# Dilated attention: four score units moved into the last value panel, the first gate panel's products moved into the last heads

## The edit

Four of the twelve units of scores leave `dil`: units 0 and 1 now stand ahead of the last value panel, units 2 and 3 between its two halves. VectorE masks them there, and ScalarE takes the first pair's exponentials there, ahead of evacuating that panel. In `dil` TensorE makes unit 4 before it waits for that evacuation.

The three passes of the first gate panel move into `dil`: one after the values of slot 4, one after the turning of slot 6, one after the values of slot 6. They write `bank[2]`, which the scores no longer use by then. ScalarE splits the second gate panel after the last pair's exponentials, and VectorE does so ahead of the last outputs. `dil_end` and the operands made of its result come one gate panel later.

```diff
             for i in range(3):
-                e = wide(w, base + 3072 + 2 * i * PC, ready, av[:, :, 2 * i * PC:2 * (i + 1) * PC])["n"]
+                if i == 2:
+                    step("dil_first", units=(0, 1))
+                e = wide(w, base + 3072 + 2 * i * PC, ready, av[:, :, 2 * i * PC:2 * (i + 1) * PC],
+                         (lambda: step("dil_first", units=(2, 3))) if i == 2 else None)["n"]
...
                 r = panel(w[:, :, 10752 + i * PC:10752 + (i + 1) * PC], KD, PC, "A", u_op, [], by="act",
-                          evac=("gate_bias", act_t[:, i % 2, :], "b_gate_2", 2 * i, i))
+                          evac=("gate_bias", act_t[:, i % 2, :], "b_gate_2", 2 * i, i), in_dil=i == 0)
                 step("gate_ya", i=i, evac=r["n"])
-                if i == 0:
+                if i == 1:
                     step("dil_end")
-                if i == 1:
+                if i == 2:
                     rs = [operand(...) for j in range(2)]
...
 # TensorE
+            def dil_first(r):
+                pe.wait_ge(sem("dil_turn_copied"), 12)
+                pe.wait_ge(sem("ya_ready"), 1)
+                for i in r["units"]:
+                    scores(i)
             def dil(r):
+                gate = panels[r["panel"]]
+                def gate_part(part):
+                    if part == 0:
+                        pe.wait_ge(sem("dil_masked"), 12)
+                        pe.wait_ge(sem("w_hi_ready"), gate["p"] + 1)
+                    for b in range(4):
+                        last = col_part(gate, part, b, part == 2 and b == 3)
+                    if part == 2:
+                        last.then_inc(sem("panel_used"), 1)
...
-                for i in range(5):
-                    scores(i)
+                scores(4)
+                pe.wait_ge(sem("act_evac"), r["evac"])
                 for p in range(DIL_S // 2):
                     turn(2 * p)
                     if 3 * p + 5 < n_units:
                         scores(3 * p + 5)
+                    if p == 3:
+                        gate_part(1)
                     turn(2 * p + 1)
                     values(2 * p)
                     for i in (3 * p + 6, 3 * p + 7):
                         if i < n_units:
                             scores(i)
+                    if p >= 2:
+                        gate_part(2 * (p - 2))
                     values(2 * p + 1)
...
 # ScalarE
+            def dil_first(r):
+                if r["units"] == (2, 3):
+                    weights(0)
+                    weights(1)
             def dil(r):
                 for p in range(DIL_S // 2):
-                    weights(2 * p)
-                    weights(2 * p + 1)
+                    if p:
+                        weights(2 * p)
+                        weights(2 * p + 1)
+                    if p == 3:
+                        split_hi_to(r["panel"] + 1)
                     turned(2 * p)
                     turned(2 * p + 1)
...
 # VectorE: the body of the unit loop is now dil_unit(i), as it was
+            def dil_first(r):
+                dve.wait_ge(sem("dmask_loaded"), 16)
+                for i in r["units"]:
+                    dil_unit(i)
             def dil(r):
-                for p in range(DIL_S // 2):
...
+                for i in range(4, 3 * DIL_S // 2):
+                    dil_unit(i)
+                    if i == 8:
                         outputs(0)
+                split_lo_to(r["panel"] + 1)
                 outputs(1)
```

More of the change, by code:

```diff
@@ L306, in panel, with wide @@
             return r
-        def wide(w, c0, ready, dst):
+        def wide(w, c0, ready, dst, between=None):
             nonlocal n_col, n_act
             for half in range(2):
+                if half and between:
+                    between()
                 get = (lambda kk, half=half: u_op(4 * half + kk))
@@ L704, in split_view, with col_bank @@
             return t[:, r["p"] % SPLIT_SLOTS, 0:r["kt"] * r["nc"]]
+        def col_bank(r):
+            return bank[2] if r.get("in_dil") else colb[:, r["c"] % 3, :]
         def col_bank_free(eng, n):
@@ L893, in col_part @@
                     for m in range(max(r["nc"] // P, 1)):
-                        o, m_ = colb[:, r["c"] % 3, T * m:T * m + T], slice(P * m, P * m + P)
+                        o, m_ = col_bank(r)[:, T * m:T * m + T], slice(P * m, P * m + P)
                         pair = (w[:, kk, m_], xo) if r["kind"] == "A" else (xo[:, m_], w[:, kk, :])
@@ L909, in gemm @@
                 p = r["p"]
+                if r.get("in_dil"):
+                    return
                 late = ("u_ready", "op_ready")
@@ L1303, in dil_turn, with scores @@
                 last.then_inc(sem("dil_turned"), 1)
-            def dil(r):
[L1306 to L1320, removed]
+            def scores(i):
+                pair, u = i // 3, i % 3
+                if i >= 2:
+                    pe.wait_ge(sem("dil_masked"), i - 1)
+                for j, g, at, n, _ in dil_units[u]:
+                    t = 4 * g + pair
+                    for par in range(2):
+                        last = mm(dil_banks[i % 2][par][:, at:at + n], qt[halves[par], t, P * j:P * j + P],
+                                  kt_[halves[par], t, 0:n])
+                last.then_inc(sem("dil_scores"), 1)
+            def dil_first(r):
[3 more added lines that the diff above has]
+                    scores(i)
+            def dil(r):
+                gate = panels[r["panel"]]
[7 more added lines that the diff above has]
+                        last.then_inc(sem("panel_used"), 1)
                 def turn(a):
@@ L1370, in _ @@
                    "hg_level": hg_level, "hg_out": hg_out, "gd_chunks": gd_chunks, "gd_norm": gd_norm, "ret_scores": ret_scores,
-                   "ret_values": ret_values, "ret_norm": ret_norm, "dil_turn": dil_turn, "dil": dil,
+                   "ret_values": ret_values, "ret_norm": ret_norm, "dil_turn": dil_turn, "dil_first": dil_first, "dil": dil,
                    "dil_end": dil_end}
@@ L1451, in panel @@
                     act.wait_ge(sem("panel_used"), r["p"] + 1)
-                src = colb[:, r["c"] % 3, :]
+                src = col_bank(r)
                 src2 = src.rearrange("p (a b) -> p a b", b=T)
@@ L1787, in dil_turn, with weights @@
                     .then_inc(sem("dil_turn_copied"), 1)
-            def dil(r):
[L1790 to L1798, removed]
+            def weights(a):
+                act.wait_ge(sem("dil_max"), a + 1)
+                d = ds_[a % 4]
+                for j in range(NT):
+                    at, n = (0, 3 * P) if j == 0 else (3 * P, 6 * P)
+                    ins = act.activation(d[:, at:at + n], d[:, at:at + n], ACT.Exp,
+                                         bias=dneg[:, 2 * a + j:2 * a + j + 1],
+                                         accum_out=drow[:, 2 * a + j:2 * a + j + 1])
+                ins.then_inc(sem("dil_p"), 1)
+            def dil_first(r):
+                if r["units"] == (2, 3):
+                    weights(0)
+                    weights(1)
+            def dil(r):
                 def turned(a):
@@ L1816, in _ @@
                    "gd_chunks": gd_chunks, "gd_norm": gd_norm, "ret_sines": ret_sines, "ret_values": ret_values,
-                   "ret_norm": ret_norm, "dil_sines": dil_sines, "dil_turn": dil_turn, "dil": dil}
+                   "ret_norm": ret_norm, "dil_sines": dil_sines, "dil_turn": dil_turn, "dil_first": dil_first, "dil": dil}
             for what, r in schedule:
@@ L2309, in dil_rope, with dil_unit @@
                 ins.then_inc(sem("dil_roped"), 1)
+            def dil_unit(i):
+                p, u = i // 3, i % 3
+                dve.wait_ge(sem("dil_scores"), i + 1)
+                for par in range(2):
+                    if p >= 2 and u == 0:
+                        dve.wait_ge(sem("dil_p_turned"), 2 * (p - 2) + par + 1)
+                    n, at = sum(v[3] for v in dil_units[u]), dil_units[u][0][4]
+                    ins = stt(ds_[2 * (p % 2) + par][:, at:at + n], dil_banks[i % 2][par][:, 0:n], DIL_D ** -0.5,
+                              dmask[:, at:at + n], ALU.mult, ALU.add)
+                ins.then_inc(sem("dil_masked"), 1)
+                if u < 2:
+                    return
+                dve.wait_ge(sem("dil_masked"), 3 * p + 3)
+                for a in (2 * p, 2 * p + 1):
+                    d = ds_[a % 4]
+                    dve.tensor_reduce(dmax[:, 2 * a:2 * a + 1], d[:, 0:3 * P], AX.X, ALU.max)
+                    link(dve.tensor_reduce(dmax[:, 2 * a + 1:2 * a + 2], d[:, 3 * P:9 * P], AX.X, ALU.max))
+                    ts(dneg[:, 2 * a:2 * a + 2], dmax[:, 2 * a:2 * a + 2], -1.0, None, ALU.mult).then_inc(sem("dil_max"), 1)
+            def dil_first(r):
+                dve.wait_ge(sem("dmask_loaded"), 16)
+                for i in r["units"]:
+                    dil_unit(i)
             def dil(r):
-                dve.wait_ge(sem("dmask_loaded"), 16)
                 def outputs(q):
```

(2 more changed lines are left out.)

## What the kernel has to compute

```python
u = rmsnorm_2(h, g_pre_mix[i])
proj = u @ w_in[i]
rq, rk, rv, rg, aq, ak, av, gr, ga = jnp.split(proj, split_points, axis=-1)
...
ya_branch = yr.reshape(B, S, RET_V_W).astype(h.dtype) @ w_ret_out[i]
ya = dilated_attention(aq..., ak..., av..., positions)      # 8 slots x 3 groups, head width 64
yb_branch = ya.reshape(B, S, DIL_OUT_W).astype(h.dtype) @ w_dil_out[i]
mixed = jax.nn.sigmoid(gr + b_gate[i, 0]) * ya_branch + jax.nn.sigmoid(ga + b_gate[i, 1]) * yb_branch

# dilated_group, for each of the three groups (dilation 1, 4, 16):
s = jnp.einsum('bcnqhe,bcnkhe->bcnhqk', qs, kk) * (hd ** -0.5)
s = jnp.where(mask[None, None, :, None], s, -1e30)
lse = jax.nn.logsumexp(s, axis=-1)
pr = jnp.exp(s - lse[..., None])
o = jnp.einsum('bcnhqk,bcnkhe->bcnqhe', pr, vv)
# the groups of a slot are merged with softmax(lse) as weights
```

## Baseline

| what | value |
| --- | --- |
| median of three executions (lowest, highest) | 1800.99 us (1799.88, 1803.67) |
| the profiled execution's own time | 1801.35 us |
| span of the profiled execution | 1799.5 us |
| TensorE busy in matmuls | 1744.5 us, 97% |
| VectorE busy | 1085.0 us, 60% |
| ScalarE busy | 932.3 us, 52% |
| granted TensorE clock, mean | 0.995 of full speed |
| chain that ended last | PE 82%, ACT 7%, DVE 6%, issue 2%, POOL 2% |

### One profiled run, no edit

How to read it: one execution, slowest core, us unless ns; L and a number is a source line. 1 busy time by engine, 2 the same in 40 slices (tenths; PEclk the granted TensorE clock), 3 DMA queues, 4 the chain that set the end, 5 groups by cost and what they waited for, 6 DMA issues and landing times.

```text
span 1799.5 us, 32199 instructions
## 1 busy us (share of the span) xinstructions
PE 1744.5 (97%) x14108; PEld 1634.6 (91%) x14108; DVE 1085.0 (60%) x1266; ACT 932.3 (52%) x1033; POOL 102.8 (6%) x82
## 2 busy tenths in 40 slices
PE   8999998999999999999899999999999989999996
PEld 7999998899999999998899999989898779999996
DVE  5554789574457444698765446564465466775557
ACT  5433686564336433587663435544444454654445
POOL 0000001000000000001000000692000000000000
PEclk9999999999999999999999999999999999999998
DMA  7555562255554655562145554556255504555550
GB/s 255 185 189 186 154 187 72 73 181 184 188 185 157 200 182 189 163 189 95 57 155 189 187 188 151 180 192 209 81 176 176 187 25 168 163 186 187 188 179 33
DMA packets 206956, 290.94 MB, mean 162 GB/s; under 512 B 4608, under 2 KB 170624, under 8 KB 206688
## 3 DMA queue, kind: packets, MB, share of 16 engines
q1 hardware_dynamic: 206368, 287.11, 48.9%
q0 software_dynamic: 448, 1.77, 0.3%
HBM read 287.81 MB, written 1.05 MB: 161 GB/s over the span
## 4 chain that ended last, share of the span: by engine, by line
PE 82%; ACT 7%; DVE 6%; issue 2%; POOL 2%; DMA 0%; SPq 0%; DVEq 0%; ACTq 0%; POOLq 0%
PE colb L851 53%; PE acc L851 27%; ACT w_hi L1393 2%; DVE u L1926 2%; PE aux L851 1%; DVE w_lo L1841 1%; PE acc L1003 0%; DMA raw<-ffn_gate 0%; DVE x L1962 0%; ACT arena L1804 0%; POOL arena L741 0%; DVE u L1961 0%; ACT L1487 0%; PE colb L1329 0%; ACT L1475 0%
## 5 line engine op out<-in xcount | busy, mean ns | idle before, releaser
L1841 DVE TENSOR_TENSOR w_lo<-raw,w_hi 128x2048 fp32r<-128x2048 f32 x271 | 630.4, 2327 | 486.8 <-ACT w_hi L1393 486.3
L1393 ACT ACTIVATE w_hi<-raw 128x2048 fp32r<-128x2048 f32 x271 | 516.6, 1906 | 369.9 <-PE acc L851 193.3
L851 PE MATMUL colb<-u_hi,w_hi 128*128 128x256 f32 x2256 | 299.1, 284 | 0.8 <-ACT u_hi L1583 0.2
L851 PE MATMUL colb<-u_lo,w_hi 128*128 128x256 f32 x2256 | 293.9, 283 | 0.0
L851 PE MATMUL colb<-u_hi,w_lo 128*128 128x256 f32 x2256 | 293.8, 283 | 0.0
L851 PEld LDWEIGHTS colb<-u_hi,w_hi 128*128 128x128 f32 x2256 | 285.0, 191 | 9.0 <-ACT u_hi L1583 3.5
L851 PEld LDWEIGHTS colb<-u_lo,w_hi 128*128 128x128 f32 x2256 | 280.9, 192 | 0.0
L851 PEld LDWEIGHTS colb<-u_hi,w_lo 128*128 128x128 f32 x2256 | 280.9, 192 | 0.0
L851 PE MATMUL acc<-op_hi,w_hi 128*128 128x256 f32 x544 | 96.9, 286 | 0.9 <-ACT arena L1718 0.9
L851 PE MATMUL acc<-w_hi,op_hi 128*128 128x512 f32 x384 | 96.2, 392 | 0.0
L851 PE MATMUL acc<-op_hi,w_lo 128*128 128x256 f32 x544 | 95.6, 284 | 0.2
(11 more groups left out here) (328 smaller groups left out, 1920.5 us busy)
## 6 DMA issues: line engine op xcount, KB each, us to landing
raw<-w_in SPq DMA_DIRECT2D x78, 1024.0 KB, 5.1
raw<-ffn_gate SPq DMA_DIRECT2D x44, 1024.0 KB, 5.3
raw<-ffn_up SPq DMA_DIRECT2D x44, 1024.0 KB, 5.3
raw<-ffn_down SPq DMA_DIRECT2D x44, 1024.0 KB, 4.8
raw<-w_up SPq DMA_DIRECT2D x16, 1024.0 KB, 5.3
raw<-w_down SPq DMA_DIRECT2D x16, 1024.0 KB, 4.9
raw<-w_out SPq DMA_DIRECT2D x8, 1024.0 KB, 5.0
raw<-w_ret_out SPq DMA_DIRECT2D x8, 1024.0 KB, 4.9
```

The lines of the kernel that those rows point to most:

```text
L851: return pe.matmul(o, a, b, start=start, stop=stop, skip_group_check=True)
L1393: act.activation(split_view(w_hi, r), raw[:, p % RAW_SLOTS, 0:r["kt"] * r["nc"]], ACT.Copy)\
L1841: tt(split_view(w_lo, r), raw[:, p % RAW_SLOTS, 0:r["kt"] * r["nc"]], split_view(w_hi, r).bitcast(F32), ALU.subtract).then_inc(sem("w_lo_r ...
```

## Forecast, written ahead of the run

The prediction took a round trip between engines to bound the attention, and TensorE the panels around it. Gains of 3.0 us in front and 3.3 at the back, 6.3 less half a microsecond, gave 1795.2 us, range 1793.0 to 1798.3.

## On the chip

About level: a run takes 0.36% less time than it did.

The changed kernel took 1795.18 us (median of 8 executions, 1794.19 to 1795.98) against 1800.95 us for the kernel before (8 executions, 1799.56 to 1803.67). The ratio is 0.9964, with a 95% interval of 0.9955 to 0.9973: some 6.5 us less by the ratio, 5.8 by the medians.

A forecast was written before the change was run, and what follows sets the result against it.

The forecast's parts named there:

- What bounds the stretch: In the attention: a round trip between engines, not TensorE, sets the pace; TensorE is busy 4.33 of 8.00 us of first scores.
- The front: From the last value panel to the first copy of turned weights: copy starts near 1440.3 instead of 1443.32, gaining 3.0 us.
- the early exponentials carry the front: Around the last value panel: first pair's exponentials end near 1435.5 instead of 1443.32, with split, evacuations, turning and copy behind them.
- The back: In pairs 3 and 4: the gate panel's 5.95 us fill gaps, less 1.92 for a split and 0.7 excess, gaining 3.3.
- The half microsecond taken off for small waits: On the whole sum: half a microsecond deducted from the 6.3 us gain for small waits.
- The rival: First exponentials delayed, evacuation ending after 1442, and round trips lengthened by thirds and split: about 1803 us; slower overall given 0.05.

## Afterwards

### Why the prediction was right in its time and mechanism, and which term was mis-sized

**The main cause.** In the attention a round trip runs between the engines: scores, mask and maxima, exponentials, turning, copy, values. The change started the first of these trips under the last value panel, and put the first gate panel's products, which do not depend on it, into TensorE's waits near the end. Over 55.9 us of the trace from the last value panel on, TensorE idled 10.23 us before and 4.13 after. Counted from the start of the last pass of the panel ahead of the last value panel, the first gate panel is done 5.77 us earlier. The times say the same: 1800.95 to 1795.18 us, where 1795.2 had been forecast, with a range of 1793.0 to 1798.3.

**What bounds the stretch.** It was said that a round trip and not TensorE sets the pace in the attention, and that TensorE sets it around it. That holds at the two ends, from which it had been read: ahead of the first copy TensorE was idle for 3.72 of 9.40 us, and in the last pair with the gate panel for 4.24 of 16.20. Between them TensorE had little left to wait for: pairs 1 to 3 took 19.3 us before, of which it was busy 17.03, and 19.4 after. The work behind the heads kept the lead, as `w_dil_out` starts 5.68 us earlier. The Trainium skill says, in "Perfetto Trace Analysis", section "Identifying Performance Opportunities", under "Optimization Strategy", that a kernel may have several regimes whose most contended engine differs, and that interleaving them may help. The trace agrees: the matmuls of panels, the regime in which TensorE was the limit, and the stretches in which it waited now overlap, and 5.77 us came out.

**The front, forecast 3.0 us, measured 2.46.** This is the term that was mis-sized. With the scores and exponentials early and the gate panel as before the kernel took 1798.77 us against 1802.06 for the kernel before, and its first copy came 2.46 us earlier in the trace. The forecast put the mask of unit 2 (a unit is one of three sets of scores of a pair) at the middle of the value panel, near 1429.9. But TensorE must make unit 2 there first (1429.65 to 1430.47), which the forecast left out. And units 0 and 1 cost the panel 1.8 us and not 1.5 (counted from the start of the same pass as above, the last value panel began at 0.91 us before and at 2.73 after); two fifths of the 4.33 us that five units had taken would have been 1.7. So the mask came at 1430.47, which is 1431.1 on the clock of the trace before, where that pass starts 0.66 us later: 1.2 us late. The span from the mask of unit 2 to the end of the exponentials held, 5.5 us before and 5.6 after (1430.47 to 1436.06). Two later pieces were shorter than forecast and gave back 0.7: split and evacuations on ScalarE 2.8 us instead of 3.2 (1435.5 to 1438.7), as neighbouring rows overlap (the split's row is 1.89 us long and the next begins 1.80 behind its start), and from there to the first copy 1.3 instead of 1.6. So the front came within 0.54 us partly by luck, as misses of either sign stand against each other.

**That the early exponentials carry the front** was implied by the way the sum was made, as a chain through them. The runs do not bear it out. With the four units of scores, their masks and maxima early and the exponentials back in the heads the first copy came 0.16 us later and the ratio to the kernel before was 0.9964, the same as with them early. ScalarE has split, evacuations and exponentials to do around the panel's end in either order; what counts is that scores and maxima are ready.

**The back, forecast 3.3 us, measured 3.33.** It was 5.95 us of gate panel less 1.92 for the second gate panel's split ahead of the last pair's first copy less 0.7 for the part of the last pass that outgrows its gap. With the gate panel in the heads and all scores as before the kernel took 1798.38 us against 1802.06 for the kernel before. In its trace the last pair's first copy came 1.77 us later, and from there to the gate panel's end 5.10 us were saved, so the outgrowth was 0.85. The two costs were each 0.15 us off, in opposite directions, so that the exact sum is luck and the mechanism is not. The split is really paid, and not hidden behind the gate panel's second pass: with the split between the last pair's two copies the second gate panel starts 1.06 us earlier in the trace.

**The half microsecond taken off for small waits.** The sum was 6.3 and the trace shows 5.77, so the deduction was the right size for the wrong reason, which is luck: behind the heads only 0.09 us is lost again, and the difference is the front's 0.54. That the median came within 0.1 us of the forecast rests on this.

**The rival.** It was said that the time would be near 1803 if two things came together: VectorE's split between its units delays the first exponentials until the evacuation ends after 1442, and the gate panel's passes with the split lengthen the round trips instead of filling them. VectorE did put a split between units 1 and 2 and another ahead of unit 4. But unit 2's mask waited for TensorE (VectorE stood idle for 2.78 us ahead of it), the evacuation ended at 1438.8, and the next maxima were ready at 1443.7, before ScalarE came to them at 1444.90. The second thing failed too, as the passes in the heads gained 3.33 us by themselves.

**Left open.** In the front the gate panel's split and the evacuations, 2.8 us, are still on the path of the changed kernel. Whether another order of ScalarE's work there saves time was not tried beyond moving the exponentials. The split between the last pair's two copies is shown to gain in one trace alone: its ratio, 0.9957 (0.9944 to 0.9969), overlaps the changed kernel's 0.9964 (0.9955 to 0.9973). And the scores, masks and maxima of the front were moved together, so what each of them is worth by itself stays open.

### What to carry to other kernels

Where one stage waits on a round trip between engines and its neighbours are bound by TensorE, products that depend on neither can fill the waits, and the gain is read as a sum: what is filled, less what the fill puts on another engine's part of the trip. Look at where the support work of the moved product lands, here ScalarE's split: a place in that engine's own wait cost 1.06 us less in the trace than a place ahead of the copy. And when a start is moved forward, count the moved engine's own time ahead of the first result, as unit 2 of the scores, which the forecast left out, cost 0.8 us.

### What the runs showed of the hardware

The granted TensorE clock stayed at 1.00 of full speed (2.4 GHz) in every stretch whose busy time is shown here, in the kernel before too, where on the way to the first copy of turned weights TensorE was busy 5.68 of 9.40 us and waited up to 2.17 us at a time. So filling the waits gained idle time only and no clock. The gate panel's passes took as long between the heads as in a panel of their own: 16 products in 2.17 us at 1459.32 of the changed kernel, 2.18 us at 1472.79 of the kernel before.
